# Last projection of a two-layer hybrid model: routing batches moved by one tile, a new end, and the odd tile's plain halves split in one operation

## The chip, the cores and the metric

The kernel runs on one core of one Trainium2 chip. The metric is the device time of one execution in microseconds (us); the median of three executions is shown. The profile is that of one execution. TensorE multiplies, VectorE (DVE), ScalarE (ACT) and GpSimd (POOL) do the rest, and SyncE (SP) issues most of the DMAs.

## The reference, cut to what matters

Two layers follow each other: a state-space mixer with its mixture of experts, then a short-convolution mixer with its own. The change lies in the second layer, between its convolution and its experts.

```python
def short_conv_mixer(h, w_in, conv_w, w_out):
    b_g, c_g, v = jnp.split(h @ w_in, 3, axis=-1)
    u = c_g * v
    z = causal_depthwise_conv(u, conv_w)         # 3 taps
    return (b_g * z) @ w_out                     # the last projection

x  = x + (1 + g1) * short_conv_mixer(...)        # T = 4096 tokens, D = 1024
hn = modulate(rmsnorm(x, norm2_g[i]), sh2, sc2)
g_prob   = softmax(hn @ wg + bg)                 # 4 groups, the best one taken
e_logits = hn @ we + be                          # 8 experts in each group, the best two
order    = argsort(expert of each token)         # then the experts' products
```

All products are float32 in accuracy: each operand is split in a high part (fp32r, ScalarE's copy) and a low part (the rest, VectorE's subtraction), and three TensorE passes make one product (`product`, L139 to L145).

## The kernel before, in words

The kernel is a chain of phases; each starts when every engine has ended the one ahead. Three of them matter here.

**conv_in** (L2964 on) makes z and stores it, by Strassen-like products of seven (`Seven`). At its end it prepares the next phase in the memory that both share (`Ahead`, L2949): it loads the weights of the last projection, makes high and low parts of the weights 0 to 3 and the operands 0 to 2. The low part of weight 3 is GpSimd's (L3451, after L3450's wait); the others are VectorE's (`next_low`, L3571). Its last two stores of z are ScalarE's (L3235), and ScalarE ends with a wait until both have landed (L3236).

**project_out** (L1698) is the last projection, with the residual, the norm, the router and the routing. The 32 tiles of 128 tokens (NT = 32) go in 16 pairs p of an even and an odd tile. Each pair takes seven products r = 0 to 6 of 12 matmuls (`op`, L2167), whose left operands are: the two plain halves of the odd tile's rows (r = 0, 1), a quarter of the even tile (4), and sums and differences (2, 3, 5, 6). The results lie in four PSUM banks used in turn. Every engine's order is written out by hand, in seven slots s for each pair:

- TensorE: product r, and between them the router's work for tiles of the pair ahead: after r = 3 it turns the normed rows of tile 2(p-1) (`turned_hn`, L2189, 8 transposes), after 4 the router's products of that tile (`router_halves`, L2204), after 5 their sum (`router_sum`, L2212) and, in even pairs, the ranks of a batch (`batch_ranks`, L2196), after 6 it turns tile 2(p-1)+1, whose products and sum come after r = 0 and 1 of the next pair. A turn of tile n first waits until VectorE has read the logits of tile n-1 (`lg_out`), because both lie in the PSUM tensor pH.
- VectorE (`slot`, L1964): reads the banks into x (`from_bank`, L1952), forms sums (`left_sums`, L1926 to L1939), low parts (`low`, L1943), norms (`normed`, L1957 to L1960), reads logits (`out_logits`, L1853: tile 2(p-2)+1 at the end of slot 2, tile 2(p-1) in slot 6).
- Routing comes in batches of tiles (`BATCHES`, L1238: seven of 4, then 2 and 2). A batch takes three steps on VectorE: `choose` (L1874 to L1882: best group and first expert), `settle` (L1891 to L1906: second expert and masks) and `place` (L1913 to L1918: each token's place in its expert's list). Batch b is chosen in slot 3 of the odd pair 2b+3, settled in slot 3 and placed in slot 6 of the even pair after it. In the last pair, batch 6 is chosen in slot 3, settled in slot 5 and placed in slot 6.
- GpSimd writes the records of a placed batch, two indirect DMAs for each tile (L1837).
- ScalarE makes high parts (`high`, L2084), copies bank 0 (`keep`, L2106), squares and roots (L2097, L2099), copies the turned rows (`out_h`, L2110) and half-logits (`out_lT`, L2114).
- SP loads: the weight 5, rows of x, the odd tile's rows of pair 1, then eight small loads (norm, modulation, router), then the even tile's rows of pair 1 (L1783 to L1794), then a fixed cycle for each pair.

After the last pair come the last tiles one after the other: turn, products, sum, logits, `choose`, `settle`, ranks, `place` of batch 7 (tiles 28, 29) and batch 8 (tiles 30, 31).

**moe** (L2264): the experts of that layer. GpSimd first writes the records of the last batch (`LASTS`, L2404: four indirect DMAs), everything else waits for them: the first records are read back, the pages (L2408), the rows of the first tile (L2422), and then the first product starts.

```python
# VectorE, slot(p, s) of project_out, L1972 to L1995, shortened
elif s == 1:
    c(tt(x[:, A], x[:, A], kept[:], ALU.add))
    if more: low(q, 0)
    if p: normed(p - 1, 1)
elif s == 2:
    from_bank(p, 1, x[:, A], x[:, A])
    if more: low(q, 1); left_sums(q, 1); left_sums(q, 2)
    if p >= 2: out_logits(2 * (p - 2) + 1)
elif s == 3:
    from_bank(p, 2, u2[:], kept[:])
    if more: low(q, 2)
    if chosen_at(p) is not None: choose(chosen_at(p))
    elif placed_at(p) is not None: settle(placed_at(p))
```

## Time and profile before

| | us |
|---|---|
| median of 3 executions | 6134.78 (6132.9 to 6139.69) |
| the profiled execution | 6134.56 |
| its span, first to last instruction | 6132.8 |
| TensorE busy | 5823.3 (95%) |
| VectorE busy | 3881.5 (63%) |
| ScalarE busy | 2218.6 (36%) |
| GpSimd busy | 2205.8 (36%) |

Mean granted TensorE clock over the span: 0.972 of full speed.

The span goes from the first instruction to the last; the metric holds 1.8 us more. In the rows, line numbers are the kernel's; each row of a timeline has the start and the duration in us, the engine, the line, the operation with what it writes and reads, and in brackets how long the engine was idle ahead of it and what released it. A matmul record of 128x512 lasts 0.39 us, but the next one starts 0.23 us after it, as they are pipelined. On VectorE, an instruction that needs nothing of the one ahead starts about 0.08 us ahead of that one's recorded end. In the profiled execution project_out runs from 4202.6 to 4636.8 us.

### The profile page before, as it was taken

To read this page: it belongs to the slowest core of one execution; us is meant where nothing else is said; L and a number is where in the kernel's file an instruction comes from. 1 tells how busy PE (TensorE), PEld (TensorE's weight loads), DVE (VectorE), ACT (ScalarE), POOL (GpSimd) and SP (SyncE) were. 2 spreads that over 40 slices of the span, in tenths; PEclk is the share of its full clock that TensorE was granted. 3 is DMA by queue.
4 is the path that set the end of the run, shared out by engine and by line. 5 is a ranking of instruction groups with operands and counts; after the bars stand their busy time and mean duration, and the time that the engine had idled before them with its cause. 6 is when DMAs were issued, how large, how long until landed. Compare 5 with 4: busy or idle time off the path is not lost. (4 is left out here: it accounts for less than half of the span.)

```text
span 6132.8 us, 83088 instructions
## 1 busy us (share of the span) xinstructions
PE 5823.3 (95%) x28082; PEld 4748.1 (77%) x28083; DVE 3881.5 (63%) x5502; ACT 2218.6 (36%) x3316; POOL 2205.8 (36%) x2123
## 2 busy tenths in 40 slices
PE   7999989999889999999989999998997999999994
PEld 5876668888768888888868888886775888888884
DVE  5889955554445544555536588888995454556555
ACT  2334432222234433434425333323333333444434
POOL 6555538870022322323224433340112222222222
PEclk9999989999999999999989999999997999999997
DMA  4565664442167667767647666665545656777767
GB/s 153 170 191 156 188 226 151 141 136 83 66 225 222 196 182 209 215 193 221 190 128 275 246 201 216 224 201 194 169 152 191 195 157 193 210 216 243 211 199 283
DMA packets 630211, 1168.18 MB, mean 190 GB/s; under 512 B 126052, under 2 KB 222884, under 8 KB 629001
## 3 DMA queue, kind: packets, MB, share of 16 engines
q1 hardware_dynamic: 427600, 803.93, 38.8%
q0 software_dynamic: 97744, 326.67, 19.7%
q10 hardware_dynamic: 104682, 35.19, 2.2%
q8 instruction: 108, 1.77, 0.1%
q14 instruction: 77, 0.63, 0.0%
HBM read 870.66 MB, written 294.67 MB: 190 GB/s over the span
## 5 line engine op out<-in xcount | busy, mean ns | idle before, releaser
L2790 DVE SCALAR_TENSOR_TENSOR m_o<-m_pO,m_weight_of,m_gate 128x512 f32<-128x512 f32 x316 | 234.1, 747 | 713.4 <-POOLq L2435 382.8
L2757 DVE TENSOR_TENSOR m_w_lo<-m_w_raw,m_w_hi 128x1024 fp32r<-128x1024 f32 x512 | 596.4, 1216 | 0.1
L2417 POOL COPY m_gather_now<-m_gather_of 128x1 int32 (+1 forms) x161 | 180.1, 1119 | 1155.1 <-DMA x<-m_o,m_scatter_now 911.2
L2588 ACT ACTIVATE m_xT_hi<-m_pX 128x512 fp32r<-128x512 f32 x320 | 191.4, 599 | 998.8 <-PE m_pB L145 994.3
L143 PE MATMUL m_pA<-m_w_lo,m_xT_hi 128*128 128x512 f32 x1280 | 517.5, 404 | 16.5 <-DVE m_xT_lo L2768 16.5
L2576 ACT ACTIVATE m_w_hi<-m_w_raw 128x1024 fp32r<-128x1024 f32 x512 | 505.6, 1053 | 50.2 <-DMA m_w_raw<-in_moe_w_dram 28.8
L2529 PE MATMUL m_pO<-m_w_lo,m_hT_hi 128*128 128x512 f32 x1280 | 513.8, 401 | 0.5 <-ACT m_hT_hi L2593 0.5
L145 PE MATMUL m_pA<-m_w_hi,m_xT_hi 128*128 128x512 f32 x1280 | 503.1, 393 | 0.0
L144 PE MATMUL m_pA<-m_w_hi,m_xT_lo 128*128 128x512 f32 x1280 | 500.5, 391 | 0.0
L2529 PE MATMUL m_pO<-m_w_hi,m_hT_hi 128*128 128x512 f32 x1280 | 499.6, 390 | 0.0
L143 PE MATMUL m_pB<-m_w_lo,m_xT_hi 128*128 128x512 f32 x1280 | 498.1, 389 | 0.0
L145 PE MATMUL m_pB<-m_w_hi,m_xT_hi 128*128 128x512 f32 x1280 | 498.0, 389 | 0.0
L144 PE MATMUL m_pB<-m_w_hi,m_xT_lo 128*128 128x512 f32 x1280 | 497.9, 389 | 0.0
L143 PE MATMUL glu_pM<-glu_w_lo,glu_sT_hi 128*128 128x512 f32 x1024 | 409.4, 400 | 1.6 <-DVE glu_w_lo L1514 1.6
L144 PE MATMUL glu_pM<-glu_w_hi,glu_sT_lo 128*128 128x512 f32 x1024 | 401.0, 392 | 0.0
L145 PE MATMUL glu_pM<-glu_w_hi,glu_sT_hi 128*128 128x512 f32 x1024 | 400.1, 391 | 0.0
L143 PE MATMUL conv_p<-conv_op_lo,conv_w_hi 128*128 128x512 f32 x1008 | 393.1, 390 | 2.6 <-DVE conv_op_lo L3505 2.6
L144 PE MATMUL conv_p<-conv_op_hi,conv_w_lo 128*128 128x512 f32 x1008 | 392.8, 390 | 0.0
L145 PE MATMUL conv_p<-conv_op_hi,conv_w_hi 128*128 128x512 f32 x1008 | 392.7, 390 | 0.0
L2763 DVE TENSOR_TENSOR m_w_lo<-m_w_raw,m_w_hi 128x1024 fp32r<-128x1024 f32 x256 | 306.3, 1219 | 76.5 <-issue 64.4
L2533 PE MATMUL m_pO<-m_w_hi,m_hT_lo 128*128 128x512 f32 x1280 | 342.1, 389 | 0.0
L2768 DVE TENSOR_TENSOR m_xT_lo<-m_pX,m_xT_hi 128x512 fp32r<-128x512 f32 x320 | 220.0, 688 | 184.3 <-ACT m_xT_hi L2588 184.3
(552 smaller groups left out, 13718.7 us busy)
## 6 DMA issues: line engine op xcount, KB each, us to landing
m_w_raw<-in_moe_w_dram SPq DMA_DIRECT2D x384, 1024.0 KB, 7.5
conv_op_raw<-xr SPq DMA_DIRECT2D x84, 1024.0 KB, 5.6
glu_ada<-in_ada_w_dram POOLq DMA_DIRECT2D x96, 256.0 KB, 3.3
a_x<-in_x_dram SPq DMA_DIRECT2D x32, 512.0 KB, 3.6
a_ada<-in_ada_w_dram POOLq DMA_DIRECT2D x64, 256.0 KB, 3.5
s_u<-u SPq DMA_DIRECT2D x64, 256.0 KB, 2.7
s_r<-k SPq DMA_DIRECT2D x64, 256.0 KB
glu_x<-in_x_dram SPq DMA_DIRECT2D x32, 512.0 KB, 5.1
```

The source lines that it names most:

```text
L143: pe.matmul(out, lh, rl, start=start, stop=False)
L144: pe.matmul(out, ll, rh, start=False, stop=False)
L145: return pe.matmul(out, lh, rh, start=False, stop=stop)
L2417: pool.tensor_copy(gx[:], gidx[:, bass.ds(t, 1)]).then_inc(gi_ready, 1)
L2529: pe.matmul(pO[:, n, :], hT_hi[:, k, :], w[:, n, k, :], start=k == 0 and w is w2_low, stop=False)
L2533: last = pe.matmul(pO[:, n, :], hT_lo[:, k, :], w2_high[:, n, k, :], start=False, stop=k == KF - 1)
L2576: act.activation(W13[s][2][:, m, k:k + 2, :], W13[s][0][:, m, k:k + 2, :], ACT.Copy).then_inc(w13_hi, 1)
L2588: act.activation(xT_hi[:, 4 * q:4 * q + 4, :], pX[:, 4 * q:4 * q + 4, :], ACT.Copy).then_inc(xt_hi, 1)
L2757: tt(W13[s][1][:, m, k:k + 2, :], W13[s][0][:, m, k:k + 2, :], W13[s][2][:, m, k:k + 2, :].bitcast(F32), ALU.subtract).then_inc(w13_lo, 1)
L2763: tt(w2_low[:, n, k:k + 2, :], w2_raw[:, n, k:k + 2, :], w2_high[:, n, k:k + 2, :].bitcast(F32), ALU.subtract).then_inc(w2_lo, 1)
L2768: tt(xT_lo[:, 4 * q:4 * q + 4, :], pX[:, 4 * q:4 * q + 4, :], xT_hi[:, 4 * q:4 * q + 4, :].bitcast(F32), ALU.subtract).then_inc(xt_lo, 1)
L2790: dve.scalar_tensor_tensor(out=ob[:, n, :], in0=pO[:, n, :], scalar=wslot[:, bass.ds(tile_, 1)], in1=gate2[:, n, :], op0=ALU.mult, op1=ALU ...
```

## The change

- `SHIFTED` batches are used by project_out and by the experts' phase of this layer: 3 tiles, then seven times 4, then 1. `choose` of batch b moves from slot 3 to the end of slot 1 of the odd pair 2b+3, ahead of the read of logits at the end of slot 2. Batch 6 is settled in slot 3 of the last pair and placed after it.
- The two plain halves of the next pair's odd tile are made high by one ScalarE operation and low by one VectorE operation of 1024 elements, in slot 2 (they were four operations of 512, the first of each kind in slot 1).
- The four PSUM banks are one tensor; tile 30's turned rows and logits use banks 1 and 2 and have an hT and logitsT of their own, and the last ranks use bank 0. So tile 30 can be turned ahead of tile 29's sum, and the last two ranks come after the sum of tile 31. VectorE ends the odd tile of the last pair ahead of its two norms; ScalarE squares it ahead of the copy of tile 29's turned rows.
- conv_in no longer waits for its last two stores of z: SP does, in project_out, ahead of its small loads (semaphore `z_last`). SP's first loads are reordered: odd rows of pair 1, weight 5, x, even rows of pair 1, x, and then the rest.
- The low part of weight 3 is made by VectorE at the start of project_out, where it was GpSimd's at the end of conv_in.

```diff
@@ Routes
+    SHIFTED = [(0, 3)] + [(t, 4) for t in range(3, NT - 1, 4)] + [(NT - 1, 1)]
+        self.shifted_columns = lambda b: [k * self.B + j for k in range(2) for j in range(self.SHIFTED[b][1])]
@@ project_out, PSUM and views
-        bank = [core.ps(ctx, f"{tag}_p{q}", [P, HALF]) for q in range(BANKS)]
-        pH = core.ps(ctx, f"{tag}_pH", [P, KD, P])
+        banks = core.ps(ctx, f"{tag}_p", [P, BANKS, HALF])
+        bank = [banks[:, q, :] for q in range(BANKS)]
+        pH_ = core.ps(ctx, f"{tag}_pH", [P, KD, P])
+        late_banks = banks[:, 1:3, :].rearrange("p a (k f) -> p (a k) f", f=P)
+        pH_of = lambda n: late_banks if n == NT - 2 else pH_[:]
+        ranks_in = lambda b: bank[0][...] if b >= LAST - 2 else pH_[:, 4, ...]
@@ project_out, SP
+            odd_rows(1)
             sp.dma_start(w_raw[5][:], wt[seven.XS[5]].rearrange("k p f -> p k f")).then_inc(w_ld, 16)
             x_odd(0)
-            odd_rows(1)
+            even_rows(1)
             x_even(0)
+            sp.wait_ge(z_last, 32)
...
-            even_rows(1)
             for p in range(PAIRS + 1):
@@ project_out, VectorE
+            def low_plain(p):
+                dve.wait_ge(left_hi, 7 * p)
+                tt(ahead.plain_lo[:, :, 0:HALF], flat(odd[p % 2]).rearrange("p (a f) -> p a f", f=HALF), ahead.plain_hi[:, :, 0:HALF].bitcast(F32),
+                   ALU.subtract).then_inc(left_lo, 2)
@@ slot(p, s)
-                    if more:
-                        low(q, 0)
                     if p:
                         normed(p - 1, 1)
+                    if chosen_at(p) is not None:
+                        choose(chosen_at(p))
                 elif s == 2:
                     from_bank(p, 1, x[:, A], x[:, A])
                     if more:
-                        low(q, 1)
+                        low_plain(q)
...
-                    if chosen_at(p) is not None:
-                        choose(chosen_at(p))
-                    elif placed_at(p) is not None:
+                    if placed_at(p) is not None:
                         settle(placed_at(p))
...
-                    if p == PAIRS - 1:
-                        settle(placed_at(p))
...
-                    if placed_at(p) is not None:
+                    if placed_at(p) is not None and more:
                         place(placed_at(p))
@@ VectorE, start and end
             left_sums(0, 3)
+            w_low(3)
...
+            odd_done(PAIRS - 1)
             normed(PAIRS - 1, 0)
-            odd_done(PAIRS - 1)
             normed(PAIRS - 1, 1)
-            out_logits(2 * (PAIRS - 2) + 1)
+            out_logits(NT - 3)
+            place(LAST - 2)
+            out_logits(NT - 2)
             choose(LAST - 1)
             settle(LAST - 1)
-            out_logits(2 * (PAIRS - 1))
             place(LAST - 1)
-            out_logits(2 * (PAIRS - 1) + 1)
+            out_logits(NT - 1)
             choose(LAST)
@@ project_out, ScalarE
+            def high_plain(p):
+                act.wait_ge(odd_ld[p % 2], 16 * (p // 2) + (16 if p % 2 else 0))
+                act.wait_ge(prod, 7 * (p - 1) + 2)
+                act.activation(ahead.plain_hi[:, :, 0:HALF], odd[p % 2]..., ACT.Copy).then_inc(left_hi, 2)
...
-                for r in {1: (0,), 2: (1,), 3: (2,), 5: (3, 4), 6: (5,)}.get(s, ()) if more else ():
+                if s == 2 and more:
+                    high_plain(q)
+                for r in {3: (2,), 5: (3, 4), 6: (5,)}.get(s, ()) if more else ():
                     high(q, r)
...
-            out_h(2 * (PAIRS - 2) + 1)
             square(PAIRS - 1, 1)
-            out_lT(2 * (PAIRS - 2) + 1)
-            for n in range(NT - 2, NT):
+            for n in range(NT - 3, NT):
                 out_h(n)
                 out_lT(n)
@@ project_out, TensorE
-                if n:
-                    pe.wait_ge(lg_out, n)
-                if n % 2 and n < NT - 1 and placed_at((n + 1) // 2) is not None:
+                if n and n != NT - 2:
+                    pe.wait_ge(lg_out, n - (1 if n == NT - 1 else 0))
+                if n % 2 and n < NT - 3 and placed_at((n + 1) // 2) is not None:
                     pe.wait_ge(r_out, placed_at((n + 1) // 2) + 1)
-                if n == NT - 1:
-                    pe.wait_ge(r_out, LAST)
+                if n == NT - 2:
+                    pe.wait_ge(read, 7 * (PAIRS - 1) + 6)
...
             router_halves(NT - 3)
+            turned_hn(NT - 2)
             router_sum(NT - 3)
-            turned_hn(NT - 2)
             router_halves(NT - 2)
             router_sum(NT - 2)
-            batch_ranks(LAST - 1)
             turned_hn(NT - 1)
             router_halves(NT - 1)
             router_sum(NT - 1)
+            batch_ranks(LAST - 1)
             batch_ranks(LAST)
@@ moe
-    ZS, LASTS = TILES + 3, routes.columns(-1)
+    ZS, LASTS = TILES + 3, (routes.shifted_columns if layer else routes.columns)(-1)
@@ conv_in
-            act.wait_ge(z_last, 32)
+            act.wait_ge(n_w_hi, BY_VECTOR + 1)
...
-            pool.wait_ge(n_w_hi, BY_VECTOR + 1)
-            pool.tensor_tensor(ahead.w_lo[BY_VECTOR][:], ahead.w_raw[BY_VECTOR][:], ahead.w_hi[BY_VECTOR][:].bitcast(F32), ALU.subtract) \
-                .then_inc(n_w_last, 1)
-            pool.wait_ge(n_w_last, 1)
```

## Rows read from the trace of the kernel before

**Rows 1.** Stretch of project_out: length, busy PE, PEld, DVE, ACT, POOL, clock, DMA share, GB/s.

```profile
4424.00:4451.00 27.00, 26.36 (x149) 20.95 (x148) 25.29 (x51) 10.41 (x19) 9.70 (x8) 1.00 0.48 157
```

**Rows 2.** Timeline of the end of conv_in; first, all executions of L3483 (ns min/median/max).

```profile
L3483 DVE SCALAR_TENSOR_TENSOR conv_z<-conv_u,conv_taps,conv_z x64: 750/752/4976, 3240.8 to 4196.9; 128x512 f32<-128x512 f32 x64
...
4183.15 4.91 POOL L3451 TENSOR_TENSOR ahead_w_lo<-ahead_w_raw,ahead_w_hi 128x2048 fp32r<-128x2048 f32 x1 [6.88 <-ACT ahead_w_hi L3224]
4190.69 8.81 ACTq L3235 DMA_DIRECT2D zT<-conv_z  x2
4198.45 0.69 DVE L3567 TENSOR_TENSOR conv_z<-conv_z,conv_b 128x512 f32<-128x512 f32 x1
```

**Rows 3.** Start of project_out: timeline, and (columns as in rows 1) its first 18 us.

```profile
4202.64 0.76 PE L143 MATMUL cout_p<-ahead_w_lo,ahead_left_hi 128*128 128x512 f32 x1 [13.37 <-PEq L104]
4202.86:4220.68 17.82, 17.73 (x72) 14.16 (x72) 10.87 (x14) 9.23 (x10) 1.26 (x4) 0.93 0.90 290
4222.09 2.29 DVE L1947 TENSOR_TENSOR ahead_w_lo<-ahead_w_raw,ahead_w_hi 128x2048 fp32r<-128x2048 f32 x1
```

**Rows 4.** Timeline of pairs 3 and 4, then of pairs 8 to 10.

```profile
4292.71 0.19 DVE L1853 TENSOR_TENSOR cout_logits<-cout_pH,cout_router_bias 128x36 f32<-128x36 f32 x1
4294.42 1.03 PE L2189 MATMUL cout_pH<-ident,cout_hn 128*128 128x128 f32 x8
4302.22 0.69 DVE L1952 TENSOR_TENSOR cout_x_even<-cout_p,cout_x_even 128x512 f32<-128x512 f32 x1 [0.33 <-PE cout_p L145]
4329.33 0.28 DVE L1913 TENSOR_TENSOR cout_tmp<-cout_pH,route_base 128x128 f32<-128x128 f32 x1
...
4429.43 0.28 DVE L1913 TENSOR_TENSOR cout_tmp<-cout_pH,route_base 128x128 f32<-128x128 f32 x1
4443.37 0.19 DVE L1853 TENSOR_TENSOR cout_logits<-cout_pH,cout_router_bias 128x36 f32<-128x36 f32 x1
4443.71 1.06 PE L2189 MATMUL cout_pH<-ident,cout_hn 128*128 128x128 f32 x8 [0.29 <-DVE cout_logits L1853]
4479.48 0.28 DVE L1913 TENSOR_TENSOR cout_tmp<-cout_pH,route_base 128x128 f32<-128x128 f32 x1
```

**Rows 5.** Stretches from the first instruction of choose, settle, place to what follows them.

```profile
4494.80:4497.93 3.13, 3.13 (x21) 2.33 (x21) 2.68 (x14) 1.02 (x1) 0.00 (x0) 1.00 0.14 52
4518.37:4522.74 4.37, 4.37 (x32) 3.52 (x32) 3.64 (x20) 1.03 (x1) 0.00 (x0) 1.00 0.06 24
4529.72:4531.76 2.04, 1.56 (x11) 1.50 (x12) 1.61 (x8) 0.46 (x1) 0.00 (x0) 1.00 1.01 321
```

**Rows 6.** Busy time and clock (seventh figure) of TensorE right after a wait.

```profile
3134.65:3137.53 2.88, 2.88 (x13) 2.31 (x13) 1.20 (x3) 0.00 (x0) 0.00 (x0) 1.00 0.80 151
3525.47:3529.69 4.22, 4.22 (x12) 3.32 (x12) 4.01 (x7) 0.00 (x0) 1.79 (x4) 0.60 1.04 358
4247.94:4253.32 5.38, 5.38 (x24) 4.16 (x25) 4.18 (x6) 1.43 (x3) 0.00 (x0) 0.51 0.03 10
```

**Rows 7.** What released those matmuls: TensorE's timeline.

```profile
3134.65 0.50 PE L143 MATMUL m_pA<-m_w_lo,m_xT_hi 128*128 128x512 f32 x1 [1.32 <-DVE m_xT_lo L2768]
3525.47 0.50 PE L143 MATMUL conv_p<-conv_op_lo,conv_w_hi 128*128 128x512 f32 x1 [1.96 <-DVE conv_op_lo L3505]
```

**Rows 8.** Timeline of the last pair and of the end, to the experts' start.

```profile
4591.08 0.18 DVE L1853 TENSOR_TENSOR cout_logits<-cout_pH,cout_router_bias 128x36 f32<-128x36 f32 x1
4593.60 1.03 PE L2189 MATMUL cout_pH<-ident,cout_hn 128*128 128x128 f32 x8
4636.64 0.17 DVE L1918 CAST route_place<-route_place_f 128x8 int32<-128x8 f32 x1
4637.90 0.20 POOL L2397 MEMSET m_ones<- 128x128 f32 x1 [9.46 <-POOLq L104]
4642.64 0.97 POOL L2404 DMA_INDIRECT slots<-route_record,route_place  x1 [0.30 <-DVEq L2721]
4648.76 1.04 POOL L2408 DMA_INDIRECT m_pages<-slots,m_page  x1 [5.16 <-DMA slots<-route_record,route_place]
```

More of the change, by code:

```diff
@@ L1698, in project_out @@
 def project_out(core, ident, tag, layer, src, wt, x_view, norm_g, wg, bg, we, be, mod_dram, x1_dram, hn_dram, routes, slots_dram,
-                ahead, ahead_at):
+                ahead, ahead_at, z_last):
     nc = core.nc
@@ L1716, in project_out @@
     r_rec, r_st = sem("route_records"), sem("route_records_stored", 2)
-    LAST = len(routes.BATCHES) - 1
-    records_of = lambda b: 16 * sum(len(routes.columns(c)) for c in range(b % 2, b + 1, 2))
+    LAST = len(routes.SHIFTED) - 1
+    records_of = lambda b: 16 * sum(len(routes.shifted_columns(c)) for c in range(b % 2, b + 1, 2))
     ODD_ROW, EVEN_ROW = (0, 1, 2, 3, 6), (4, 5)
@@ L1835, in records @@
                 pool.wait_ge(r_rec, b + 1)
-                for j in routes.columns(b):
+                for j in routes.shifted_columns(b):
                     pool.indirect_dma_start(slots_dram, bass.IndirectOffsetOnAxis(ap=routes.place[b % 2][:, j:j + 1], axis=0),
@@ L1867, in choose @@
                 c, tt, red = chosen, dve.tensor_tensor, dve.tensor_reduce
-                t0, m = routes.BATCHES[b]
+                t0, m = routes.SHIFTED[b]
                 bc = lambda a, n: a.broadcast_to([P, m, n])
-                here = logits[:, t0 % BT:t0 % BT + m, :]
+                here = logits[:, (t0 + 1) % BT:(t0 + 1) % BT + m, :]
                 gl, rec = here[:, :, 0:NG], routes.record[b % 2]
@@ L1951, in from_bank @@
                 dve.wait_ge(prod, m + 1)
-                return tt(out, bank[m % BANKS][:], other, ALU.add).then_inc(read, 1)
+                return tt(out, bank[m % BANKS], other, ALU.add).then_inc(read, 1)
             def normed(p, s):
@@ L2074, in _ @@
         def _(act):
+            def high_plain(p):
+                act.wait_ge(odd_ld[p % 2], 16 * (p // 2) + (16 if p % 2 else 0))
+                act.wait_ge(prod, 7 * (p - 1) + 2)
+                act.activation(ahead.plain_hi[:, :, 0:HALF], odd[p % 2].rearrange("p k f -> p (k f)").rearrange("p (a f) -> p a f", f=HALF), ACT.Copy) \
+                    .then_inc(left_hi, 2)
             def high(p, r):
@@ L2170, in op @@
                     pe.wait_ge(left_lo, m - 1)
-                if p == 0 and r >= 4:
-                    pe.wait_ge(w_lo_ready, r - 3)
+                if p == 0 and r >= 3:
+                    pe.wait_ge(w_lo_ready, r - 2)
                 if m >= BANKS:
@@ L2175, in op @@
                 for k in range(KH):
-                    last = product(pe, bank[m % BANKS][:], (hi[r][:, k, :], lo[r][:, k, :]), (w_hi[r][:, k, :], w_lo[r][:, k, :]),
+                    last = product(pe, bank[m % BANKS], (hi[r][:, k, :], lo[r][:, k, :]), (w_hi[r][:, k, :], w_lo[r][:, k, :]),
                                    k == 0, k == KH - 1)
@@ L2193, in batch_ranks @@
                 pe.wait_ge(r_mask, b + 1)
-                m = routes.BATCHES[b][1]
-                out = pH[:, 4, 0:m * NE]
+                if b == LAST - 2:
+                    pe.wait_ge(read, 7 * (PAIRS - 1) + 3)
+                elif b > LAST - 2:
+                    pe.wait_ge(r_out, b)
+                m, out = routes.SHIFTED[b][1], ranks_in(b)
                 pe.matmul(out, upper[:], tmp[:, 0:m, :].rearrange("p t e -> p (t e)"), start=True, stop=False)
@@ L2203, in router_halves @@
                     at_ = 64 * (k % 2)
-                    last = pe.matmul(pH[at_:at_ + NL, 1, :], wr[:, k, :], hT[:, k, :], start=k < 2, stop=k >= KD - 2)
+                    last = pe.matmul(pH_of(n)[at_:at_ + NL, 1, :], wr[:, k, :], hT_of(n)[:, k, :], start=k < 2, stop=k >= KD - 2)
                 last.then_inc(lt_psum, 1)
@@ L2211, in router_sum @@
                 pe.wait_ge(lt_out, n + 1)
-                pe.matmul(pH[:, 0, 0:NL], lT[0:64 + NL, :], select[0:64 + NL, :], start=True, stop=True).then_inc(lg_psum, 1)
+                pe.matmul(pH_of(n)[:, 0, 0:NL], lT_of(n)[0:64 + NL, :], select[0:64 + NL, :], start=True, stop=True).then_inc(lg_psum, 1)
             for p in range(PAIRS):
@@ L2958, in __init__ @@
         self.left_raw, self.left_lo, self.left_hi = zip(*(both("left", k, [P, KH, P], r) for r, k in enumerate((16, 20, 0, 28, 40, 32, 36))))
+        self.plain_hi, self.plain_lo = kb("plain_hi", 18, [P, 2, 2 * HALF], F32R), kb("plain_lo", 16, [P, 2, 2 * HALF], F32R)
+        views = lambda a: tuple(a[:, n, 0:HALF].rearrange("p (k f) -> p k f", f=P) for n in range(2))
+        self.left_hi, self.left_lo = views(self.plain_hi) + self.left_hi[2:], views(self.plain_lo) + self.left_lo[2:]
         self.src_odd, self.src_even, self.src_odd2 = (kb(f"src{n}", k, [P, KD, P]) for n, k in enumerate((12, 4, 24)))
@@ L2961, in __init__, with conv_in @@
         self.size = 160
-def conv_in(core, ident, tag, x_dram, norm_g, mod_row, w_in, conv_w, xr_dram, ws_dram, z_dram, w_next, gate_row, wt_dram, ahead, next_at, first_w):
+def conv_in(core, ident, tag, x_dram, norm_g, mod_row, w_in, conv_w, xr_dram, ws_dram, z_dram, w_next, gate_row, wt_dram, ahead, next_at, first_w, z_last):
     nc = core.nc
```

34 lines of the change are left out of this document (20 added, 14 removed).

## The prediction

> **What bounds the kernel now.** I read four things: the busy time by stretch of project_out, the timelines of VectorE and TensorE there, the hand-over from conv_in, and the end up to the experts' first products. In the middle of project_out TensorE is busy for 26.36 of 27 us and VectorE for 25.29 [rows 1]. It looks like TensorE's stage. The timeline says otherwise: VectorE's instructions follow each other with hardly a gap, so its 25.3 us are a full queue, and TensorE is what waits, 0.29 us ahead of the turn at 4443.71, for the logits that VectorE began to read at 4443.37 [rows 4]. One round of two pairs, from place to place (4429.43 to 4479.48), takes 50.05 us [rows 4], and it is VectorE's. What is to be seen: the two engines are within some per cent, and they are tied at fixed points. The turn of tile n needs the logits of tile n-1 read. So the order on VectorE counts, not only its sum.
>
> **The change part by part.** *End of conv_in.* A VectorE instruction that takes 0.75 us took 4.98 once [rows 2]: it lay beside GpSimd's low part of weight 3, 4.91 us from 4183.15. With that gone from GpSimd, VectorE's queue, which is the phase's tail (last instruction to 4199.14), ends 4.2 us earlier. The last products ended some 10 us ahead of it (TensorE idle for 13.37 at 4202.64 [rows 3]), so they don't take its place. **-4.2.**
>
> *The wait for z.* From VectorE's end (4199.14) to the next phase (4202.64) lie 3.5 us. ScalarE's issue ends 0.36 after VectorE [rows 2], and a phase change alone takes 1.1 (4636.81 to 4637.90 [rows 8]). So 1.5 is left and the landing, some 2 us, goes; SP now waits for it, and only the small loads stand behind. **-1.9.**
>
> *Start of project_out.* VectorE works 10.87 of the first 17.82 us [rows 3], so it idles for 6.95, of which 3.94 would go with the earlier even rows (idle before the sum at 4220.68) and the rest with shorter waits for ScalarE, which itself waited for the odd rows. Added is the low part of weight 3: 2.29 long [rows 3], 2.2 in a full queue. TensorE's product 3 doesn't wait for it: three products of 12 x 0.23 are ahead of it. If all idle but 0.1 goes, VectorE is 6.95 - 0.1 - 2.2 = 4.7 earlier at the point at which TensorE later waits for it. Bounds: only the 3.94 goes (-1.7), or all (-4.8). I take **-4.7**, since every load that it waited for is issued 7 to 12 us ahead of its use.
>
> *One operation for two.* An operation's successor starts 0.08 ahead of its recorded end. Two subtractions of 0.69 (as long as a bank read [rows 4]) so fill 1.22 us of the queue; one of 1024 elements, an estimate from twice their work, 1.15. That is 0.07 a pair, 1 us in all; on ScalarE it is hidden. It is in the rounds below.
>
> *The moved choose.* `choose` of four tiles fills 3.13 us [rows 5]. It now stands ahead of the read of logits that the turn waits for. Before, from the place at 4429.43 to that read are 13.94 us, and 0.34 more to the turn (4443.71) [rows 4]. After: 13.94 + 3.13 - 0.07 + 0.34 = 17.34. TensorE would be there at 13.83 (4443.71, less 0.29 of idle and the 0.16 by which an unhindered matmul overlaps). It stalls 3.5 us in every odd pair.
>
> Is it given back? VectorE has 3.13 less to do behind the turn, but it needs products 4 and 5 of that pair, which TensorE makes after it. In pair 3 VectorE already waits for product 5 (0.33), and reads it 7.80 after the turn (4294.42 to 4302.22); from there to the place of the next pair is 27.11 of full queue (4329.33) [rows 4]. So a round becomes 17.34 + 7.80 + 27.11 - 0.07 = 52.2 where it was 50.05: **+2.15 a round**, five rounds (odd pairs 5 to 13), +10.8. In pair 3 TensorE has 1.37 of slack (4292.71 + 0.34 against 4294.42), so of some 3.0 for three tiles 1.5 is left: **+1.5.**
>
> *The clock.* After a wait of 1.32 us twelve matmuls and one more took 2.88 at clock 1.00; after one of 1.96 twelve took 4.22 at 0.60, that is mostly at 1.2 GHz, against 12 x 0.227 = 2.72 [rows 6, 7]. A stall of 3.5 is beyond that one, and lies ahead of the very products that VectorE waits for. By the nearest row I take 1.5 for each of five: **+7.5.** Bounds: 0, and 2.6 (the 5.38 us stretch at 0.51 holds 16 small matmuls and eight of 512, some 2.8 at full clock [rows 6]). Pair 3 (idle 1.4) is nearest to the 1.32, none.
>
> *The end.* In the last pair VectorE has less work: the read at 4591.08 is 2.5 ahead of the turn at 4593.60 [rows 8], 2.2 after its 0.34. So choose costs 0.95 there. The rest are estimates on the old clock. Product 5 is read 7.8 after the turn [rows 4] and product 6 some 3.5 later, at 4605.9; root (1.5), the copy of tile 29's turned rows (1.0) and its products bring TensorE to tile 30's turn at 4610.6. A turn takes 1.03 at the full clock [rows 4], so about 1.9 at the low one, which such waits bring, and the products as much; with 1.0 for the copy between, tile 30's logits are read at about 4617. Then choose 3.1, settle to its masks 3.5, ranks 1.3, place 2.0 [rows 5]: records of batch 7 are free at 4627. They are eight now where batch 7 had four, and GpSimd needs 1.27 for each (0.97 and 0.30 of issue [rows 8]): 10.2, to 4637.2. VectorE is done with the one tile of batch 8 by 4635.5, so **GpSimd is late next**. Its last DMA must land: between 0.4 and 5 us (the 5.16 at 4648.76 is under the experts' loads [rows 8]); the queues are empty here, so I take 2. With the 1.1 of the phase change the experts start at 4640.3, against 4637.90: **+2.4** (bounds +0.8 and +5.5).
> The Trainium skill ("DMA: Bandwidth & Descriptors", Anatomy of one DMA) gives about 2.0 us as the fixed part of a GpSimd DMA, counted from its issue; that would make the end 1 us shorter than my 2 after the issue. No row shows a landing on empty queues.
>
> *Experts' start.* Two records in place of four, at 1.27, on the chain that all else waits for (4642.64, then 5.16, then the pages [rows 8]): **-2.5.** If the weights were to end that wait, 0.
>
> Sum: -4.2 - 1.9 - 4.7 + 1.5 + 10.8 + 7.5 + 2.4 - 2.5 = **+8.9**, against the profiled execution's own 6134.56 (span 6132.8). That one is 0.2 under the median of 6134.78. Prediction 6143.5, its own range 6139 to 6148.
>
> **A rule weighed.** The rows show a VectorE instruction and a GpSimd one ending together where they overlap [rows 2]. The Trainium skill ("SBUF — State Buffer", SBUF: two separate sides) calls the pair of ports that they share an exclusive lock, and says that GpSimd cannot write the descriptors of its DMAs while VectorE copies in a mode that uses both. That speaks against the new end, where eight of GpSimd's DMAs lie beside VectorE. By that rule each could be held for one of VectorE's casts of 0.17 us [rows 8], and the end would be up to 1.4 us later.
>
> **The rivals.** (a) *The stall is there, the clock stays*: +8.9 - 7.5 = +1.4, 6136.0. Against it: the wait of 1.96 [rows 6, 7]. 0.15. (b) *The rounds don't lengthen*, because VectorE gets ahead elsewhere and the turn isn't late: then -4.2 - 1.9 - 4.7 - 1.0 + 1.4 - 2.5 = -12.9, 6121.7. For it: VectorE's total is no larger. Against it: VectorE never waits between place and turn, and TensorE already waits there [rows 4]. 0.12. (c) *Slower*: each of the six stalls costs 2.6 at the low clock: +8.9 + 5 x 1.1 + 2.6 = +17.0, 6151.6. It decides from 1.8 for each. For it: the 5.38 stretch, in which nothing ran at the full clock at first [rows 6]. 0.23. (d) *GpSimd's landing is the dear one*, 5 us: +3.1, 6146.6, with the forecast in all else. 0.08. My forecast: 0.42.
>
> **How the numbers follow.** A measurement of this kernel tells about 0.2% (12.3 us) from no change: 6122.5 to 6147.1. (b) lies at the lower edge, half below with some error of the other terms: faster 0.08. (c) is above, and of the forecast and (d) the upper parts: slower 0.3. Same 0.62. The range leaves out (b)'s lower part and the top of (c): 6126 to 6153.
>
> **What would show it.** Right: the turn after product 3 of each odd pair idle for 3.3 us on VectorE's logits, the clock under 1.00 behind it, VectorE idle ahead of bank reads of product 5, rounds near 53.7; project_out starting 6 us earlier at 4196.5; weight 6 made without a wait for the even rows; GpSimd's records as the last work of the phase; two records at the experts' start. Wrong: rounds of 50 us; stalls with the clock at 1.00; L3483 still 4.98 long; VectorE, not GpSimd, last.

## The result

The changed kernel took 6145.15 us (median of 20 runs, 6140.07 to 6153.0); the kernel before, in 20 runs beside it, 6136.37 (6129.93 to 6145.94). The ratio is 1.0015, 95% interval 1.0009 to 1.0022: 9 us slower, by a difference that is within 0.2% of the time but larger than its uncertainty. The profiled execution of the changed kernel has a span of 6146.2 us at a mean granted clock of 0.973; the one before had 6132.8 at 0.972.

### The profile page after: what moved, and what is told of

Its sections match the earlier page's. It is cut to its first block and busy times, and to the rows that moved or that the text cites. A ratio compares the mean times of both kernels' runs of the same rounds, so it can differ in the third digit from the quotient of the medians.

```text
span 6146.2 us, 83068 instructions
## 1 busy us (share of the span) xinstructions
PE 5817.2 (95%) x28082; PEld 4743.9 (77%) x28083; DVE 3877.9 (63%) x5488; ACT 2218.3 (36%) x3301; POOL 2191.5 (36%) x2122
## 5 line engine op out<-in xcount | busy, mean ns | idle before, releaser
L2786 DVE TENSOR_TENSOR m_w_lo<-m_w_raw,m_w_hi 128x1024 fp32r<-128x1024 f32 x256 | 306.1, 1218 | 77.0 <-issue 64.6
```

The source lines that it names most:

```text
L2786: tt(w2_low[:, n, k:k + 2, :], w2_raw[:, n, k:k + 2, :], w2_high[:, n, k:k + 2, :].bitcast(F32), ALU.subtract).then_inc(w2_lo, 1)
```

## The profile after

*The hand-over.* Timeline of the end of conv_in and the start of project_out (L3505 is L3483 of before, L3589 is L3567).

```profile
4189.31 8.80 ACTq L3261 DMA_DIRECT2D zT<-conv_z  x2
4195.55 0.75 DVE L3505 SCALAR_TENSOR_TENSOR conv_z<-conv_u,conv_taps,conv_z 128x512 f32<-128x512 f32 x1
4197.06 0.69 DVE L3589 TENSOR_TENSOR conv_z<-conv_z,conv_b 128x512 f32<-128x512 f32 x1
4199.61 0.76 PE L143 MATMUL cout_p<-ahead_w_lo,ahead_plain_hi 128*128 128x512 f32 x1 [7.49 <-PEq L104]
4200.44 2.37 DVE L1963 TENSOR_TENSOR ahead_w_lo<-ahead_w_raw,ahead_w_hi 128x2048 fp32r<-128x2048 f32 x1
4248.78 1.03 PE L2209 MATMUL cout_pH<-ident,cout_hn 128*128 128x128 f32 x8
```

In the kernel before, the slow instruction is this row:

```profile
4183.63 4.98 DVE L3483 SCALAR_TENSOR_TENSOR conv_z<-conv_u,conv_taps,conv_z 128x512 f32<-128x512 f32 x1
```

It lies beside GpSimd's operation [rows 2], whose recorded end (4188.06) is 0.55 us ahead of its own. The same step takes 0.75 in the changed kernel. TensorE stands idle for 7.49 between the phases, where it was 13.37 [rows 3]: 5.9 less. From there to the turn of tile 1 (4248.78) are 49.17 us; before they were 54.59, 5.4 more. VectorE's sum that needs the even rows comes 12.99 us after the first product (18.04 before), which is 5.05 of the 5.4; the rest came later, on the way to tile 1's turn.

*A round.* Timeline from place to place (L1923), with the turn (L2209) and the read of logits (L1863) that releases it (of the second turn, the row shows the first four of eight transposes). The first five rows are a round at the full clock, the last three are of one in which it fell.

```profile
4375.86 0.28 DVE L1923 TENSOR_TENSOR cout_tmp<-cout_pH,route_base 128x128 f32<-128x128 f32 x1
4392.86 0.19 DVE L1863 TENSOR_TENSOR cout_logits<-cout_pH,cout_router_bias 128x36 f32<-128x36 f32 x1
4393.20 1.06 PE L2209 MATMUL cout_pH<-ident,cout_hn 128*128 128x128 f32 x8 [3.36 <-DVE cout_logits L1863]
4401.04 0.69 DVE L1968 TENSOR_TENSOR cout_x_even<-cout_p,cout_x_even 128x512 f32<-128x512 f32 x1 [0.85 <-PE cout_p L145]
4428.14 0.28 DVE L1923 TENSOR_TENSOR cout_tmp<-cout_pH,route_base 128x128 f32<-128x128 f32 x1
...
4445.49 0.73 PE L2209 MATMUL cout_pH<-ident,cout_hn 128*128 128x128 f32 x4 [3.37 <-DVE cout_logits L1863]
4454.92 0.69 DVE L1968 TENSOR_TENSOR cout_x_even<-cout_p,cout_x_even 128x512 f32<-128x512 f32 x1 [0.82 <-PE cout_p L145]
4482.02 0.28 DVE L1923 TENSOR_TENSOR cout_tmp<-cout_pH,route_base 128x128 f32<-128x128 f32 x1
```

Place to turn is 17.34 us, turn to the read of product 5 is 7.84, and from there to the next place 27.10: 52.28. VectorE waits there for product 5 (0.85), which TensorE makes after the late turn. In the second round the middle piece is 9.43 and the other two are the same, so that it is 53.88. Stretches of TensorE from one turn to the next, in these two rounds (the clock is the seventh figure):

```profile
4393.20:4403.80 10.60, 10.60 (x62) 8.57 (x63) 8.19 (x13) 4.83 (x9) 0.00 (x0) 1.00 0.22 68
4445.50:4457.60 12.10, 12.10 (x62) 9.84 (x63) 8.10 (x13) 4.82 (x9) 0.00 (x0) 0.86 0.18 54
```

The same 62 matmul records, 12.10 us where the clock fell. It fell behind three of the five stalls of 3.21 to 3.37 us (4339.32, 4445.49, 4499.35) and not behind the other two. From the turn that follows the first ranks (4322.61; 4329.81 before) to the sixth such turn (4588.64; 4580.23 before) are 266.03 us; before there were 250.42: **15.6 more**, of which about 11.1 are stalls and 4.5 are clock, by the kernel below whose stalls are filled.

*The merged operation.* Timeline of VectorE.

```profile
4442.63 1.21 DVE L1953 TENSOR_TENSOR ahead_plain_lo<-ahead_src,ahead_plain_hi 128x1024 fp32r<-128x1024 f32 x1
```

*The end.* Timeline from tile 30's logits over the place of batch 7 and of batch 8 (L1928 ends both) to the experts' pages.

```profile
4622.72 0.20 DVE L1863 TENSOR_TENSOR cout_logits<-cout_p,cout_router_bias 128x36 f32<-128x36 f32 x1 [0.36 <-PE cout_p L2235]
4632.81 0.17 DVE L1928 CAST route_place<-route_place_f 128x8 int32<-128x8 f32 x1
4633.31 0.97 POOL L1847 DMA_INDIRECT slots<-route_record,route_place  x1 [0.67 <-DVEq L1929]
4642.20 0.97 POOL L1847 DMA_INDIRECT slots<-route_record,route_place  x1 [0.30 <-issue]
4643.04 0.17 DVE L1928 CAST route_place<-route_place_f 128x8 int32<-128x8 f32 x1
4650.63 0.20 POOL L2420 MEMSET m_ones<- 128x128 f32 x1 [7.46 <-POOLq L104]
4652.82 0.97 POOL L2427 DMA_INDIRECT slots<-route_record,route_place  x1 [0.30 <-issue]
4659.55 1.04 POOL L2431 DMA_INDIRECT m_pages<-slots,m_page  x1 [5.76 <-DMA slots<-route_record,route_place]
```

Eight records from 4633.31 to 4643.17, and the next phase only 7.46 us after them. VectorE's last operation ends at 4643.21, level with GpSimd's last issue. The last record's packets move from 4643.7 to 4644.0; from 4644.2 on to the next phase no DMA queue moves a packet and no engine runs an instruction. So most of those 6.4 us (7.46 less the 1.1 of a phase change) isn't time in which data moves. From the last turn behind ranks to the experts' phase it was 57.67 us (4580.23 to 4637.90) and is 61.99: 4.3 more. The same end took 64.20 and 63.80 us in two kernels below, with the same instructions, while the old end takes 57.58 to 57.88 in four of them; so 4.3 is what one execution shows, and others show up to 6.5. From there to the experts' first product it was 30.51 and is 29.0: 1.5 less.

## The experiments

### Choose back behind the read, and the clock by itself

The first kernel gives the logits eight places, so that choose can stand in slot 3 again:

```diff
-logits = room.take("logits", [P, BT, NL]);  here = logits[:, (t0 + 1) % BT: ... + m]
+logits = sb("logits", [P, 2 * BT, NL]);     here = logits[:, (t0 + 1) % (2 * BT): ... + m]
@@ VectorE, slot 1
-                    if chosen_at(p) is not None:
-                        choose(chosen_at(p))
@@ VectorE, slot 3, behind low(q, 2)
+                    if chosen_at(p) is not None:
+                        choose(chosen_at(p))
```

> The changed kernel, but with eight places for logits instead of four, so that choose can stand where it stood in the kernel before (slot 3, behind the read of logits that the turn waits for). All else of the change is kept. My theory (choose ahead of that read stalls TensorE by 3.4 us in five rounds and costs 15.6 us there, 1.25 in pair 3): rounds of 50.0 us again, no idle of 3.4 ahead of the turns, clock 1.00 throughout, time 16 to 17 us under the changed kernel, so about 6128 to 6129 (ratio to the kernel before 0.9987). Rival (the rounds are long for another reason: the merged operations, the low part moved from slot 1 to slot 2, or banks in one piece): rounds stay near 53, time within 2 us of the changed kernel's 6145.

Measured: 6130.19 us, ratio 0.9994 (0.9985 to 1.0003); its span is 6127.8. Two turns of TensorE's timeline, and a round (two pairs, columns as before):

```profile
4433.28 1.06 PE L2209 MATMUL cout_pH<-ident,cout_hn 128*128 128x128 f32 x8 [0.22 <-DVE cout_logits L1863]
4444.64 1.06 PE L2209 MATMUL cout_pH<-ident,cout_hn 128*128 128x128 f32 x8 [0.56 <-DVE cout_logits L1863]
```

```profile
4419.50:4469.50 50.00, 48.87 (x276) 38.88 (x277) 46.78 (x94) 19.75 (x34) 9.03 (x8) 1.00 0.50 169
```

The five rounds take 249.7 us (266.0 with choose ahead of the read). VectorE's busy time in a round is 46.78 here and 46.98 in the changed kernel: the same work, 2.3 to 3.9 us apart by where one step stands. The rival (other parts of the change lengthen the rounds) is out. The time is 15 us lower in the medians and 13 by the ratios, where 16 to 17 were expected. Its tail is 3.2 us longer, 65.16 against 61.99, and one row has most of that:

```profile
4612.11 0.28 ACT L2134 ACTIVATE cout_logitsT<-cout_pH 100x128 f32<-100x128 f32 x1 [4.78 <-DMA xr<-conv_mix]
```

This copy of tile 31's half-logits begins 2.8 us after the products that it reads had ended (4609.31); in the changed kernel it begins 1.1 after them. The ranks of batch 7 come behind it on TensorE, and VectorE reads them 3.1 us later than in the changed kernel (45.57 after the last turn behind ranks against 42.44). The DMA that the row names is one of an earlier phase, so what held ScalarE isn't known.

The second kernel leaves choose where the change puts it, and lets TensorE work in the stall:

```diff
+        spare = core.ps(ctx, f"{tag}_spare", [P, HALF])
@@ TensorE, ahead of turned_hn behind product 3
+                    if p >= 5 and p % 2 and p < PAIRS - 1 and r == 3:
+                        for _ in range(13):
+                            pe.matmul(spare[:], w_hi[3][:, 0, 0:P], w_hi[3][:, 0, :], start=True, stop=True)
```

> The changed kernel with 13 matmuls of 128x512 on weights, into a bank that nothing reads, between product 3 and the turn of the five pairs 5 to 13: TensorE works where it would stand idle for 3.4 us (13 x 0.227 = 2.95 us). Theory that the idle time is what lets the clock fall: the turn to the next turn takes 10.6 in all five rounds (12.2 in three of them before), clock 1.00, rounds 52.3, time 4 to 5 us under the changed kernel, about 6140.5. Rival (the 12.2 come of something else, VectorE's or ScalarE's order after the stall): no difference, rounds of 53.8 stay in three of five. Second rival: the filling runs over the moment at which the logits are read, and the turns come later: time 0 to 2 us above.

Measured: 6140.15 us, ratio 1.0009 (1.0 to 1.0018). The filling, the turn and the stretch to the next one:

```profile
4440.22 3.11 PE L2247 MATMUL cout_spare<-ahead_w_hi 128*128 128x512 f32 x13
4443.70 1.06 PE L2210 MATMUL cout_pH<-ident,cout_hn 128*128 128x128 f32 x8 [0.38 <-DVE cout_logits L1864]
```

```profile
4443.70:4454.30 10.60, 10.60 (x62) 8.56 (x63) 8.15 (x13) 4.83 (x9) 0.00 (x0) 1.00 0.22 67
```

All five rounds are now 52.2 to 52.3 us, 261.5 together where they were 266.0. So the idle time is what lets the clock fall, and the stall itself costs (261.5 - 250.4) / 5 = 2.22 a round. The time fell by 5.0 in the medians and 3.7 by the ratios; this kernel's tail was 2.2 longer (64.20). The turn comes at the same place in the round, so the filling stands in nobody's way.

### The hand-over put back

The changed kernel, with weight 3's low part on GpSimd again, ScalarE's wait for z at the end of conv_in, and the even rows behind the constants:

```diff
-            act.wait_ge(n_w_hi, BY_VECTOR + 1)
+            act.wait_ge(z_last, 32)
@@ GpSimd, end of conv_in
+            pool.tensor_tensor(ahead.w_lo[BY_VECTOR][:], ahead.w_raw[BY_VECTOR][:], ..., ALU.subtract)
@@ VectorE, start of project_out
-            w_low(3)
@@ SyncE: w_raw[5], x_odd(0), odd_rows(1), x_even(0), the constants, then even_rows(1)
```

> The changed kernel with the hand-over between the two phases as it was: GpSimd makes the low part of weight 3 at the end of conv_in, ScalarE waits there for its last stores of z, and SP loads the second pair's even rows after the constants. Theory: the VectorE instruction beside GpSimd's takes 5 us again (+4.2), the wait is back (+1.9), the start of the projection is 5.4 us longer: 11 us above the changed kernel, about 6156 (ratio to the kernel before 1.0033). Rival (part of what was gained at the start is given back by pair 3 anyway, where TensorE stalls 1.5 us): 6 to 10 us above.

Measured: 6155.76 us, ratio 1.0038 (1.0024 to 1.0052), 10.6 above the changed kernel's median. Timelines of VectorE and TensorE:

```profile
4182.69 4.97 DVE L3506 SCALAR_TENSOR_TENSOR conv_z<-conv_u,conv_taps,conv_z 128x512 f32<-128x512 f32 x1
4201.69 0.76 PE L143 MATMUL cout_p<-ahead_w_lo,ahead_plain_hi 128*128 128x512 f32 x1 [13.36 <-PEq L104]
```

The 4.97 is back, and the idle time of 13.36; the start of the projection is 55.70 us to the turn of tile 1. That is 1.1 longer than in the kernel before, and 0.96 of it is VectorE's sum waiting longer for the even rows. The gain of the hand-over is real: 5.9 and 6.5 in the two traces, 12.4. Pair 3 takes back 0.2 of it (from the turn of tile 1 to the one behind the first ranks 73.61 here, 73.83 in the changed kernel; stalls of 1.25 and 1.47). The medians say 10.6 and the ratios 14, as the two kernels were timed at different times.

Two more kernels rest on the kernel before. In the first the hand-over and the merged halves stand by themselves (batches, choose and end as before):

```diff
@@ the kernel before, with the change's hunks for z_last, w_low(3), odd_rows(1), even_rows(1) and:
-                    if more:
-                        low(q, 0)
                     if p:
                         normed(p - 1, 1)
@@ VectorE, slot 2
-                        low(q, 1)
+                        low_plain(q)
@@ ScalarE, slot 2
+                if s == 2 and more:
+                    high_plain(q)
```

In the second one these last three hunks are left out, so that the two halves are made apart.

> The kernel before with two parts of the change alone: the hand-over between the phases (low part of weight 3, wait for z, order of the loads) and the two plain halves in one high and one low operation. The batches, choose and the end stay as before. Theory (these two parts are the whole gain, 5.9 + 5.4 us and about 0.1 a pair; the shifted batches are the loss): rounds of 49.95 us, the experts' phase starting as long after the last place as before (57.7), time 12 to 13 us under the kernel before, about 6123 (ratio 0.9980). Rival (VectorE or the placement of the batches gives it back in the middle): 4 to 8 us under.

> As the run with the hand-over and the merged halves, but the two plain halves are made by four operations of 512 elements, in the places of the kernel before. Theory (one operation for two saves what lies between two instructions, some 0.07 us of VectorE's queue a pair): rounds of 50.05 us against 49.95, time 1 us above the merged one, which only the trace can tell. Rival (the moved low part, not its merging, makes the rounds shorter or longer): rounds differ by over 0.3.

Measured: merged 6127.51 us, 0.9986 (0.9977 to 0.9995); apart 6125.12, 0.9982 (0.9973 to 0.9992). Each beats the kernel before and the changed kernel; between the two of them nothing can be told by time. The expected 12 to 13 under lie within both intervals; the middles are 8.6 and 11. In the trace of the merged one all steps are there: 48.94 us from the first product to the turn of tile 1, 250.1 for the five rounds, 57.9 from the last place's turn to the experts' phase. Four of the merged kernel's rounds take 49.93 to 49.98 and the fifth 50.24; three of the other's take 50.02 to 50.06 and two 50.38. The usual rounds differ by about 0.08, 0.04 a pair; the long ones aren't explained.

A third puts the wait for z back into the merged one:

```diff
+            act.wait_ge(z_last, 32)
             act.wait_ge(n_w_hi, BY_VECTOR + 1)
```

> The kernel with the hand-over and the merged halves, but ScalarE waits at the end of conv_in for its last two stores of z again. Theory (the landing is some 2 us, of which the phase change doesn't hide any): project_out starts 3.0 to 3.5 us after the last operation of VectorE in place of 1.8, time 1.5 us above. Rival (the phase change waits for the stores by itself, as it did for GpSimd's): the same start, 1.8 after VectorE.

Measured: 6126.02 us, 0.9987 (0.9978 to 0.9996). First VectorE instruction of project_out:

```profile
4201.10 0.06 DVE L2041 MEMSET cout_eps<- 128x1 f32 x1 [3.70 <-PEq L104]
```

It comes 3.70 after the one ahead, where it is 2.07 without the wait: 1.63 us, by the trace. The times don't tell the two kernels apart.

### The end: landing, records, and TensorE's clock

The changed kernel, with no wait for the last records in project_out; the experts' phase has it, ahead of its pages:

```diff
-            for b in (LAST - 2, LAST - 1):
-                pool.wait_ge(r_st[b % 2], records_of(b))
+            pool.wait_ge(r_st[LAST % 2], records_of(LAST - 2))
@@ experts, GpSimd and ScalarE
             pool.wait_ge(rec_st, 16 * len(LASTS))
+            pool.wait_ge(*landed)
```

> The changed kernel, but the last projection's phase doesn't wait for its last records (batches 6 and 7) to land; the experts' phase waits for them together with its own two, ahead of its pages. Theory (the 7.46 us between GpSimd's last issue and the next phase are 1.1 of phase change and some 6.3 of landing, which can run beside the next two records and their own landing): the experts' phase starts 1 to 1.5 us after GpSimd's last issue, pages are issued 6 us earlier, time 6 us under the changed kernel, about 6139. Rival (the queue serves them in turn and the last two land no earlier): pages at the same time, 0.

Measured: 6145.92 us, 1.0018 (1.0009 to 1.0027): no gain. GpSimd's timeline:

```profile
4644.31 0.96 POOL L1847 DMA_INDIRECT slots<-route_record,route_place  x1 [0.30 <-issue]
4651.37 0.21 POOL L2419 MEMSET m_ones<- 128x128 f32 x1 [6.09 <-POOLq L104]
...
4660.00 1.04 POOL L2432 DMA_INDIRECT m_pages<-slots,m_page  x1 [5.47 <-DMA slots<-route_record,route_place]
```

The theory fell in this form. With no wait on the landing left in GpSimd's program for the last batch (only for the batch before it, whose last issue was 17 us earlier), the phase still starts 6.09 us after GpSimd's last issue, 1.4 earlier than with it, and the last packets were there by 4646.1, 5.3 us ahead of the phase. So the end of a phase seems to wait by itself for something of that length behind an indirect transfer of GpSimd; that rests on this one trace, and what it waits for isn't shown. If it is so, the time counts from GpSimd's last issue, and it can be moved by moving that issue. The kernel with late choose served for it, with four of batch 7's eight records left to the experts' phase:

```diff
-                for j in routes.shifted_columns(b):
+                for j in routes.shifted_columns(b)[:4 if b == LAST - 1 else None]:
@@ experts
+        LASTS = [(1 - LAST, j) for j in routes.shifted_columns(-2)[4:]] + LASTS
```

> The kernel with choose back behind the read and the shifted batches, but of the eight record transfers of the last but one batch GpSimd issues four in the projection's phase and leaves four to the experts' phase, ahead of its own two. Theory (the next phase starts 7.5 us after GpSimd's last issue, whatever waits for it): GpSimd's last issue is at 4622.1 in place of 4627.2, so the experts' phase starts 5.1 us earlier, at 7.5 after that issue; its pages are issued at the same time or within 0.5 us of it, since four issues of 1.27 are added there, and the whole time is unchanged (6130). Rival (the 7.5 us are a fixed price of the end of this phase and follow VectorE's last operation too): the phase starts at the same time, pages 5 us later, 6135.

Measured: 6128.84 us, 0.9989 (0.998 to 0.9998). GpSimd's timeline:

```profile
4620.38 0.97 POOL L1847 DMA_INDIRECT slots<-route_record,route_place  x1 [0.30 <-issue]
4628.49 0.21 POOL L2422 MEMSET m_ones<- 128x128 f32 x1 [7.14 <-POOLq L104]
...
4642.36 1.04 POOL L2433 DMA_INDIRECT m_pages<-slots,m_page  x1 [5.60 <-DMA slots<-route_record,route_place]
```

Counted from the last turn behind ranks (4568.67; 4569.51 in the kernel it is compared with), the phase starts at 59.82 where it was 65.16, 5.3 earlier, again 7.1 after GpSimd's last issue; the pages are issued at 73.69 in both. What the end of the phase gives, the four issues in the next one take. This kernel has the wait for the landing in its program, so it shows only that the phase's start follows GpSimd's last issue. VectorE had ended at 4624.24, more than 4 us ahead of the phase, so it doesn't set this end.

Last, the clock of the tail. In the kernel with late choose the turns of tiles 30 and 31 took 1.97 and 1.95 at a clock of 0.50, in the changed kernel 1.09 and 1.07. TensorE's waits were filled there, and in another kernel in the tail of the hand-over kernel:

```diff
+            for _ in range(10):          # and 4, 4, 5 ahead of the next three
+                pe.matmul(spare[:], w_hi[3][:, 0, 0:P], w_hi[3][:, 0, :], start=True, stop=True)
             router_halves(NT - 3)
```

> The kernel with choose back behind the read, with 23 matmuls of 128x512 on weights, into a bank that nothing reads, in TensorE's waits of the tail (10 ahead of tile 29's products, 4, 4 and 5 ahead of the next three). There the turns took 1.97 at clock 0.53 behind a wait of 2.56. Theory: the clock stays at 1.00 to tile 31's logits, as it did in the changed kernel by itself, the turns take 1.06, and the experts' phase starts 3 us earlier after the last place (62.0 against 65.2), time about 6127. Rival (the tail's length is GpSimd's and ScalarE's, and the clock adds nothing, or the filling stands in the way of the turns): within 1 us of 6130.

> The kernel with the hand-over and the merged halves (batches and end as before), with 35 matmuls of 128x512 on weights, into a bank that nothing reads, in TensorE's waits of the tail. Theory: in that tail each chain from a tile's turn to its logits takes 6.2 us at the low clock and 4.2 at the full one, and both of the last two stand on the path to the end, so the experts' phase starts 53.7 us after the last place in place of 57.9, time 4 us under that kernel, about 6122 to 6123. Rival (as in the run with the filled tail of the shifted batches, where the clock was full and the phase started only 0.5 earlier: what comes next in the tail doesn't hang on TensorE): 57.4 after the place, 6127.

Measured: 6131.41 us, 0.9991 (0.9982 to 1.0001), and 6126.48, 0.9986 (0.9977 to 0.9995). The turns were at the full clock for tiles 30 and 31 of the first and for tile 30 of the second, and the experts' phase started 64.6 (65.2 without) and 57.6 (57.9 without) after the last turn behind ranks. Both times the rival held. In the first, VectorE was done with the masks of batch 7 1.8 us earlier than without the filling, and 1.3 of that went in the wait of the first row below. In the second, tile 31's turn still ran at 0.50 (1.94), so a chain wholly at the full clock was not had there; the second row is TensorE's wait for ScalarE's copy.

```profile
4614.83 0.29 DVE L1924 TENSOR_TENSOR cout_tmp<-cout_p,route_base 128x128 f32<-128x128 f32 x1 [4.08 <-DMA conv_w_raw<-in_conv_w_in_dram]
```

```profile
4610.28 1.07 PE L2221 MATMUL cout_pH<-cout_hT,cout_router 128*36 128x128 f32 x16 [2.64 <-ACT cout_hT L2125]
```

In the first, the ranks that VectorE waited for had ended at 4611.15 by the trace and it began 3.7 us later; the DMA that the row names is one of an earlier phase, so the releaser isn't known. In the second, ScalarE's copy began at 4609.21, though the turn that it copies had ended at 4606.7. What holds them isn't shown by these traces and was not looked into by a run. Such late starts are in every trace with the new end: the copy of tile 31's half-logits, for which ScalarE stands idle and whose program waits only for TensorE's products, begins 0.76 to 3.05 us after them (1.12 in the changed kernel), each time while GpSimd issues its series of records. In the second kernel here it is the copy at 4609.21, 1.55 after the last issue of such a series had ended (4607.66). That is something the traces have in common, not a cause that they show.

## Why the prediction came out right

It said 6143.5, with 6139 to 6148 for its own mechanism; 6145.15 was measured. The terms, in its order:

- *End of conv_in and the wait for z*, -6.1: TensorE's idle time shrank by 5.9. The 4.98 went to 0.75 as forecast and comes back as 4.97 with GpSimd's operation (the two end 0.55 apart, not together); the wait for z is 1.63 where 1.9 was forecast.
- *Start of project_out*, -4.7: -5.4, outside the forecast's own bounds (-1.7 and -4.8). It held the gain to VectorE's idle time less the added low part. VectorE reached its sum 5.05 earlier and TensorE's wait of 4.53 us for the first product that uses it, at 4225.12 in the kernel before, is gone; the other 0.35 isn't shown.
- *Pair 3*, +1.5: from the turn of tile 1 to the turn behind the first ranks 73.83 us where it was 72.58, +1.25; the stall is 1.47.
- *The moved choose*, +2.15 a round: +2.22. Its three pieces, 17.34, 7.80 and 27.11 less 0.07, are 17.34, 7.84 and 27.10 in the trace. What was read as the mechanism (VectorE needs products that TensorE makes after the late turn, so the time isn't given back) is what the rows show, and with choose behind the read it is gone.
- *The clock*, +7.5: +4.5. The mis-sized term. The size of one fall was right (1.55 to 1.6 mostly), but it was counted for every stall, and it came behind three of five. In the three profiled kernels that have these stalls (changed, landing moved, hand-over put back) the time from turn to turn was 10.6 five times, 12.15 to 12.4 nine times and 13.19 once: a mean of 1.13 a stall, not 1.5. The rival that the clock stays and the one that each costs 2.6 are both out as rules; each of them was seen in single stalls. "Stalls with the clock at 1.00" stood among the signs of being wrong, and two of five stalls here are such.
- *The end*, +2.4: +4.3 in this execution. That GpSimd's issues end the phase is so only with what comes behind them: VectorE ends level with them (4643.21 and 4643.17), and it is the 7.46 behind GpSimd's last issue, less 1.1 for the phase change, that makes 6.4 where 2 was taken, between 0.4 and 5. That was the rival of the dear landing, and it held beside the forecast, not in place of it, though no packet moves in that time. The other part of the sum was too long: GpSimd's last issue was forecast 57.0 us after the last turn behind ranks and came after 54.5; within it tile 30's turn took 1.09 where 1.9 was forecast. So 4.4 too little and 2.5 too much leave 1.9. What the low clock costs in this tail stays open: in the two filled tails a late start that isn't explained stood in its place.
- *Experts' start*, -2.5: -1.5. The wait for landing behind the two records is 5.76 (5.16 for four), which is 0.6 of the missing 1.0; the rest arose behind the pages.
- *Merging*, 0.07 a pair: 0.04 in the usual rounds. The merged operation lasts 1.21 and the next one starts 1.13 after it began (1.15 was forecast); the two took 1.21 of the queue (1.22 was forecast). So on the spot it gives 0.08 a pair as forecast; why half of it doesn't reach the rounds isn't shown.

The sum of what was measured, -5.9 - 5.4 + 1.25 + 15.6 + 4.3 - 1.5, is +8.35; the forecast was +8.9 and the ratio gives 9.2. The forecast is near because errors cancelled, which is luck in the number though not in the mechanism: 3.0 too much for the clock against 1.9 too little at the end and 1.0 too little behind it. Between the two profiled executions the experts' first product is 11.2 us later, not 8.4; the rest, 2.85, arose ahead of the hand-over. It is also why project_out started at 4199.61 and not at the forecast's 4196.5. TensorE's products in conv_in, from the first to the last, took 985.6 us in the kernel before, 990.5 in the changed one, and between 985.8 and 990.6 in the other runs with the new hand-over, whose program is the same up to there. This scatter is left unexplained; it is why differences under 5 us between kernels are read here inside a phase and not from the whole.

The rule on SBUF's shared ports that was weighed (the Trainium skill, "SBUF — State Buffer", SBUF: two separate sides) would have put up to 1.4 us on GpSimd's issues beside VectorE. At the new end it did not: those eight stay at 0.96 or 0.97 us each, with small VectorE operations beside them. In the rounds it does bite. There 18 issues of the changed kernel took 1.13 to 1.87 us, and each of them began beside a VectorE operation with two inputs in SBUF of 512 or 1024 elements, and ended 0.83 to 0.94 us after that operation had:

```profile
4326.27 1.28 DVE L1975 SCALAR_TENSOR_TENSOR cout_hn<-cout_x_even,cout_stat,cout_gain 128x1024 f32<-128x1024 f32 x1
4326.55 1.87 POOL L1847 DMA_INDIRECT slots<-route_record,route_place  x1 [0.30 <-issue]
```

Where VectorE's and GpSimd's own operations lie side by side, the 4.97 and the 0.75 agree with it.

The Trainium skill ("DMA: Bandwidth & Descriptors", Anatomy of one DMA) gives about 2.0 us for the fixed part of a GpSimd DMA. In the kernel before, the records of the first layer's projection landed a median of 2.1 us after their issue, which agrees. The waits at the experts' start (5.16 and 5.76 here) and the ends of phases (6.1 to 7.5 from the last issue, 5.0 to 6.4 less the phase change) are far longer; there the measurement decides.

## What to carry to other kernels

Two engines that are both nearly full are tied at single points, and an operation is dear or free by which side of such a point it stands on: the same choose cost nothing behind the read of logits and 2.2 us a round ahead of it, without what the clock added. When a change mixes a hand-over with a new order inside the loop, time them apart: here the first alone is worth 9 to 11 us, and the second took it all and as much again. And when an engine is made the last of a phase, look at when it issues its last transfer: the next phase started 6 to 7.5 us behind that in every kernel with the new end, and taking out the explicit wait didn't help.

## What was not expected of the hardware

- The end of a phase comes 6.1 us after GpSimd's last indirect transfer, even if no instruction there waits for that batch to land (one trace); with the wait it is 7.1 to 7.5. For most of that time no DMA queue moves a packet.
- After an idle time of 3.2 to 3.4 us TensorE's granted clock fell in 10 of 15 stalls and stayed full in five, in programs that differ in nothing around them; 13 matmuls of 128x512 in the same place kept it at 1.00 in all five of that kernel. Where it fell, 12.1 us went by for work of 10.6.
- In the tails with the new end, a copy of ScalarE began 0.8 to 3.1 us and an operation of VectorE up to 3.7 us after their inputs were there by the trace (with the old end, a copy 2.5 in the one with the filled tail), while or shortly after GpSimd issued indirect DMAs. Why isn't shown.
- GpSimd's issue of an indirect DMA, 0.97 us long by itself, took up to 1.87 beside a VectorE operation of 512 or 1024 elements with two inputs in SBUF, and ended 0.83 to 0.94 us after it.
